# Handovers rebuilt around both norms of layer 0: eight tiles for the squares, separate homes for the second norm's output and the first projection, other waits, other order of splits

### Which function is being tuned?

```python
def reference(x, p, ...):
    for i in range(DEPTH):
        ...                                   # attention of layer i -> mix
        x = layer_norm(DEEPNORM_ALPHA * x + mix, ln_g[i, 0], ln_b[i, 0])
        if i % 2 == 0:
            ff = swiglu(x, ffn_w_gu[i // 2], ffn_w_down[i // 2])
        else:
            ff = moe_swiglu(x, ...)
        x = layer_norm(DEEPNORM_ALPHA * x + ff, ln_g[i, 1], ln_b[i, 1])
        x = x + (p[i] @ ple_w_proj[i]) * jax.nn.sigmoid(x @ ple_w_gate[i])
    return x
```

### What does the change do?

`sq` becomes eight buffers; VectorE adds the squares 4 and 5, and 6 and 7, and `variance` makes six products. The second norm writes its output to `xn_hi` and `xn_lo` rather than to `x_hi` and `x_lo`; the embedding's first half is copied out of the banks by ScalarE in the last round of down, and its second half takes banks 4 to 7, with weights in `e_hi` and `e_lo`, split in the last step of down. The lag between the first two chunks is set for each phase: 0 for gu and gate0, 4 for q1. The third chunk of gu and of gate0 is split into buffers of its own (`ws_hi`, `ws_lo`). The first chunk of the next phase is split ahead of the norm, the second one inside it. The wait for all of gu's results moves from the first chunk of down to the second. In gate0 the split of the new x is made tile by tile, one step behind, and q1's first chunks wait for two fewer drained banks.

```diff
-LAG = 3
+LAG = {"q0": 3, "gu": 0, "gate0": 0, "q1": 4}
+SPARED = ("gu", "gate0")
...
+def spared(name, i, j):
+    return name in SPARED and isinstance(i, int) and i == 0 and j == 2
...
+        xn_hi = at("xn_hi", [P, KD, SEQ], R32, G + 68 * KB)
+        xn_lo = at("xn_lo", [P, KD, SEQ], R32, G + 32 * KB)
+        ws_hi = at("ws_hi", [P, KD * P], R32, G + 52 * KB)
+        ws_lo = at("ws_lo", [P, KD * P], R32, G + 56 * KB)
+        e_hi = at("e_hi", [P, 4 * 256], R32, work0)
+        e_lo = at("e_lo", [P, 4 * 256], R32, work0 + 16 * KB)
+        proj_first = at("proj_first", [P, 4, SEQ], F32, work0 + 24 * KB)
+        def embed_split(name, j):
+            if name == "ple0":
+                c = slice(CH - 512 + j // 2 * 256, CH - 256 + j // 2 * 256)
+                return w_hi[j % 2][:, c], w_lo[j % 2][:, c]
+            c = slice(j * 256, (j + 1) * 256)
+            return e_hi[:, c], e_lo[:, c]
...
-        sq = [at(f"sq{i}", [P, SEQ], F32, G + (58 + 2 * i) * KB) for i in range(2)]
-        rstd = at("rstd", [P, SEQ], F32, G + 62 * KB)
+        sq = [at(f"sq{k}", [P, SEQ], F32, G + (52 + 2 * k) * KB) for k in range(KD)]
+        rstd = at("rstd", [P, SEQ], F32, G + 84 * KB)
...
-                        free_of(DRAINED[name])
-                        if name == "gate0":
-                            pe.wait_ge(proj_out, 1)
-                        for k in range(KD + LAG):
-                            if k in (0, LAG):
-                                weights(q, k // LAG)
+                        free_of(DRAINED[name] - (2 if ahead else 0))
+                        lag = LAG[name]
+                        for k in range(KD + lag):
+                            if k == 0:
+                                weights(q, 0)
+                            if k == lag:
+                                weights(q, 1)
...
-                            for c, kk in ((0, k), (1, k - LAG)):
+                            for c, kk in ((0, k), (1, k - lag)):
...
-                    if name == "gate0" and i == 0 and j == 2:
-                        pe.wait_ge(proj_out, 2)
+                    hi, lo = (ws_hi, ws_lo) if spared(name, i, j) else (w_hi[j % slots], w_lo[j % slots])
...
-                for k in range(KD):
-                    pe.wait_ge(squared, KD * n + k + 1)
-                    pe.matmul(bank[MEAN_BANK[n] + 1][:, :], mean_f[:, :], sq[k % 2][:, :], start=k == 0, stop=k == KD - 1
-                              ).then_inc(var_done, 1)
+                for k in (0, 1, 2, 3, 4, 6):
+                    if k < 4:
+                        pe.wait_ge(squared, KD * n + k + 1)
+                    else:
+                        pe.wait_ge(paired, 2 * n + k // 2 - 1)
+                    mm = pe.matmul(bank[MEAN_BANK[n] + 1][:, :], mean_f[:, :], sq[k][:, :], start=k == 0, stop=k == 6)
+                mm.then_inc(var_done, 1)
...
-                    free_of(DRAINED["proj0"])
-                elif j == 2:
-                    pe.wait_ge(centred, 2 * KD)
-                elif j == 3:
-                    pe.wait_ge(std_ready, 2)
+                    pe.wait_ge(proj_out, 1)
                 weights(BASE[name] // RAW, j)
-                s, c = embed_place(name, j)
+                hi, lo = embed_split(name, j)
                 for k in range(KP):
-                    w = slice(c + k * P, c + (k + 1) * P)
-                    mm = mm3(bank[EMBED_BANK[name] + j][:, :], w_hi[s][:, w], w_lo[s][:, w],
+                    w = slice(k * P, (k + 1) * P)
+                    mm = mm3(bank[4 + j][:, :], hi[:, w], lo[:, w],
...
-            def down_step(q, i, j, last):
+            def down_step(q, i, j):
                 weights(q, j)
+                if j == 1 and isinstance(i, int):
+                    pe.wait_ge(drained, DRAINED["down"])
...
-            pe.wait_ge(drained, DRAINED["down"])
-            quads(pe, "down", down_step)
+            first_down = BASE["down"] // RAW
+            for j in range(RAW):
+                down_step(first_down, 0, j)
+            with pe.Fori(1, COUNT["down"] // RAW) as i:
+                for j in range(RAW):
+                    down_step(first_down + i, i, j)
             mean(1)
             embed_tile("proj0", 0)
             variance(1)
             for j in range(1, RAW):
                 embed_tile("proj0", j)
-            tiles("gate0", x_hi, x_lo, arriving=KD)
-            tiles("q1", x_hi, x_lo, arriving=2 * KD)
+            tiles("gate0", xn_hi, xn_lo, arriving=KD)
+            tiles("q1", x_hi, x_lo, arriving=2 * KD, ahead=1)
...
+                    if isinstance(q, int) and spared(name, q - BASE[name] // RAW, c):
+                        act.wait_ge(raw_loaded[c], 16 * (q + 1))
+                        act.copy(ws_hi[:, 0:n], raw[c][:, 0:n]).then_inc(hi_ready, 1)
+                    else:
+                        split_hi(q + c // RAW, c % RAW, n)
...
+                        next_hi("gu", 0, BASE["ple0"] - 1)
+                    elif name == "down" and last:
+                        for c in range(RAW):
+                            embed_hi("proj0", c)
+                        next_hi("gate0", 0, BASE["proj0"] - 1)
+                    else:
                         ahead(name, q, j, last)
+                    if name == "down" and isinstance(i, int) and j == 0:
+                        project_out()
...
-            def project_out(j):
-                act.wait_ge(chunk_done, BASE["proj0"] + 2 * j + 2)
-                for s in range(2):
-                    op = act.copy(proj[:, 4 + 2 * j + s, :], bank[2 * j + s][:, :])
+            def project_out():
+                act.wait_ge(chunk_done, BASE["down"])
+                for k in range(4):
+                    op = act.copy(proj_first[:, k, :], bank[4 + k][:, :])
                 op.then_inc(proj_out, 1)
...
+                    act.activation((x_hi, xn_hi)[n][:, k, :], x_exact[:, k, :], ACT.Identity, bias=b).then_inc(shifted, 1)
...
-                    act.wait_ge(chunk_done, BASE["proj0"])
-                    embed_hi("proj0", 0)
                 for k in range(KD):
                     act.wait_ge(centred, KD * n + k + 1)
-                    if k >= 2:
-                        act.wait_ge(var_done, KD * n + k - 1)
-                    act.activation(sq[k % 2][:, :], x_exact[:, k, :], ACT.Square).then_inc(squared, 1)
-                    if n == 1 and k in (3, 5, 7):
-                        embed_hi("proj0", (k - 1) // 2)
+                    act.activation(sq[k][:, :], x_exact[:, k, :], ACT.Square).then_inc(squared, 1)
                 if n == 0:
-                    next_hi("gu", 0, BASE["ple0"])
                     next_hi("gu", 1, BASE["ple0"])
                 if n == 1:
-                    next_hi("gate0", 0, BASE["proj0"])
+                    next_hi("gate0", 1, BASE["proj0"])
                 if n == 2:
                     ahead("proj1", BASE["proj1"] // RAW, 0, False)
-                act.wait_ge(var_done, KD * (n + 1))
+                act.wait_ge(var_done, n + 1)
                 act.wait_ge(consts, CONSTS)
                 act.activation(rstd[:, :], bank[MEAN_BANK[n] + 1][:, :], ACT.Ln, bias=eps[:, 0:1]).then_inc(std_ready, 1)
                 act.wait_ge(std_ready, n + 1)
                 act.activation(rstd[:, :], rstd[:, :], ACT.Exp, scale=-0.5).then_inc(rstd_ready, 1)
-                if n == 1:
-                    project_out(0)
-                    affine_tile(n, 0)
-                    affine_tile(n, 1)
-                    affine_tile(n, 2)
-                    next_hi("gate0", 1, BASE["gate0"])
-                    affine_tile(n, 3)
-                    affine_tile(n, 4)
-                    project_out(1)
-                    affine_tile(n, 5)
-                    affine_tile(n, 6)
-                    affine_tile(n, 7)
-                else:
-                    for k in range(KD):
-                        affine_tile(n, k)
+                for k in range(KD):
+                    affine_tile(n, k)
...
-                        embedded_hi(0)
-                        embedded_hi(1)
+                        second_early("q1")
                     act.activation(sig[:, 4 * i + j, :], bank[j][:, :], ACT.Sigmoid).then_inc(gated, 1)
+                    if 4 * i + j:
+                        embedded_hi(4 * i + j - 1)
                 quads(act, name, step, peel=True)
-                if layer == 0:
-                    embedded_hi(2)
-                    second_early("q1")
-                    for k in range(3, KD):
-                        embedded_hi(k)
+                embedded_hi(KD - 1)
...
+                        split_lo(BASE["gu"] // RAW, 0, SIZE["gu"])
+                    elif name == "down" and last:
+                        for c in range(RAW):
+                            embed_lo("proj0", c)
+                        split_lo(BASE["gate0"] // RAW, 0, SIZE["gate0"])
...
-                if n == 1:
-                    embed_lo("proj0", 0)
                 dve.wait_ge(mean_done, n + 1)
```

(70 more changed lines are left out.)

### Where does the old version spend its time?

The page is one execution under the profiler, slowest core; times in us unless marked ns, Lnnn a source line. Parts: engine busy times, 40 slices in busy tenths (PEclk is TensorE's granted clock), DMA queues, the critical chain, the costliest instruction groups (busy, mean ns, idle before and its releaser), DMA issues.

```text
span 1312.4 us, 16779 instructions
## 1 busy us (share of the span) xinstructions
PE 1242.6 (95%) x6093; PEld 1032.3 (79%) x6094; DVE 654.5 (50%) x857; ACT 538.4 (41%) x723; POOL 53.5 (4%) x67
## 2 busy tenths in 40 slices
PE   7999999999999999999999999999978899999768
PEld 6889998578888887887678789987667788877557
DVE  5334544633333332322753345535575676677874
ACT  3225442442233322111632223322665565676742
POOL 0000000000000000000000000000001211131000
PEclk9999999999999999999999999999988999999979
DMA  6331122323333333330334653122397697789851
GB/s 194 97 97 49 49 65 60 101 80 96 96 96 97 97 115 107 92 88 21 111 93 87 67 100 50 49 82 71 108 332 250 207 331 238 250 294 323 286 225 56
DMA packets 199015, 174.12 MB, mean 133 GB/s; under 512 B 7601, under 2 KB 163313, under 8 KB 198961
## 3 DMA queue, kind: packets, MB, share of 16 engines
q1 hardware_dynamic: 195264, 160.01, 41.6%
q0 software_dynamic: 3120, 11.27, 2.3%
q10 hardware_dynamic: 576, 2.10, 0.4%
HBM read 164.19 MB, written 9.18 MB: 132 GB/s over the span
## 4 chain that ended last, share of the span: by engine, by line
PE 85%; DVE 5%; issue 3%; ACT 3%; DMA 3%; ACTq 0%; SPq 0%; DVEq 0%; POOLq 0%
PE bank L775 25%; PE bank L776 25%; PE bank L777 25%; DMA raw<-moe_w_down 2%; PE bank L1163 2%; PE bank L1164 2%; DVE w_lo L1797 2%; PE bank L869 1%; PE bank L1205 1%; PE bank L1139 1%; DVE x_exact L1915 1%; ACT w_hi L1650 1%; PE bank L1092 1%; PE bank L958 0%; PE bank L962 0%
## 5 line engine op out<-in xcount | busy, mean ns | idle before, releaser
L1797 DVE TENSOR_TENSOR w_lo<-raw,w_hi 128x1024 fp32r<-128x1024 f32 (+4 forms) x212 | 289.7, 1377 | 182.9 <-ACT w_hi L1321 131.4
L775 PE MATMUL bank<-x_hi,w_hi 128*128 128x512 f32 x672 | 264.6, 394 | 11.5 <-DVE w_lo L1797 4.5
L777 PE MATMUL bank<-x_hi,w_lo 128*128 128x512 f32 x672 | 262.7, 391 | 0.0
L776 PE MATMUL bank<-x_lo,w_hi 128*128 128x512 f32 x672 | 262.6, 391 | 0.0
L1321 ACT CAST w_hi<-raw 128x1024 fp32r<-128x1024 f32 (+3 forms) x133 | 143.1, 1076 | 214.5 <-PE bank L777 214.5
L775 PEld LDWEIGHTS bank<-x_hi,w_hi 128*128 128x128 f32 x672 | 126.8, 189 | 44.1 <-DVE w_lo L1797 7.3
L775 PE MATMUL bank<-w_hi,x_hi 128*128 128x256 f32 (+2 forms) x448 | 148.9, 332 | 12.5 <-issue 6.7
L777 PEld LDWEIGHTS bank<-x_hi,w_lo 128*128 128x128 f32 x672 | 126.7, 189 | 26.5
L776 PEld LDWEIGHTS bank<-x_lo,w_hi 128*128 128x128 f32 x672 | 126.7, 189 | 25.6
L776 PE MATMUL bank<-w_lo,x_hi 128*128 128x256 f32 (+2 forms) x448 | 146.1, 326 | 0.0
L777 PE MATMUL bank<-w_hi,x_lo 128*128 128x256 f32 (+2 forms) x448 | 146.1, 326 | 0.0
(11 more groups left out here) (344 smaller groups left out, 1873.7 us busy)
## 6 DMA issues: line engine op xcount, KB each, us to landing
raw<-ffn_w_gu SPq DMA_DIRECT2D x44, 512.0 KB, 3.8
raw<-moe_w_gu SPq DMA_DIRECT2D x24, 768.0 KB, 7.2
raw<-a_w_qkv SPq DMA_DIRECT2D x24, 512.0 KB, 3.8
raw<-moe_w_gu SPq DMA_DIRECT2D x32, 384.0 KB, 6.0
raw<-moe_w_down SPq DMA_DIRECT2D x16, 768.0 KB, 7.4
raw<-ffn_w_down SPq DMA_DIRECT2D x16, 704.0 KB, 4.5
raw<-kvf_w SPq DMA_DIRECT2D x16, 512.0 KB, 6.7
ring<-moe_w_down SPq DMA_DIRECT2D x16, 512.0 KB
```

The source lines that it names most:

```text
L775: pe.matmul(o, s_hi, m_hi, start=start, stop=False, skip_group_check=True)
L776: pe.matmul(o, s_hi, m_lo, start=False, stop=False, skip_group_check=True)
L777: return pe.matmul(o, s_lo, m_hi, start=False, stop=stop, skip_group_check=True)
L1797: return dve.tensor_tensor(dst, a, b, ALU.subtract)
```

### How fast was the old version?

| what | value |
|---|---|
| time, median of 3 runs | 1316.91 us (1315.0 to 1319.22) |
| the profiled execution: its own time | 1314.12 us |
| the profiled execution: its span | 1312.4 us |
| PE (TensorE) busy | 1242.6 us, 95% of the span |
| DVE (VectorE) busy | 654.5 us, 50% |
| ACT (ScalarE) busy | 538.4 us, 41% |
| mean granted TensorE clock | 0.982 of full speed |
| chain that ended last | PE 85%, DVE 5%, issue 3%, ACT 3%, DMA 3% |

### What was expected?

TensorE, busy 1242.6 of 1312.4 us, sets the time, so gains come only at phase borders: 4.3 + 3 + 4 + 4 + 0.7 = 16 us, or 1301 us, range 1296 to 1308.

### Did it help?

Change in run time: -1.4%.

| what | before | after |
|---|---|---|
| time, median of 4 runs | 1317.49 us (1315.0 to 1319.22) | 1298.72 us (1295.92 to 1303.61) |
| span of the profiled execution | 1312.4 us | 1294.2 us |
| PE busy | 1242.6 us, 95% | 1229.3 us, 95% |
| mean granted clock | 0.982 | 0.985 |

The ratio after to before is 0.9864, with a 95% interval of 0.9842 to 0.9886: about 18.8 us off. Forecast were 1301 us, with 1296 to 1308.

The account below looks back on a forecast made before the run.

Parts of the forecast that it names:

- First norm and gu: Border from the first norm into gu: an earlier scaling (2.5 us) and lag 0 (about 1.8 us) together give 4.3 us.
- the scaling starts 2.5 us sooner: First norm: one split taken ahead, squares that don't wait and six variance products instead of eight start the scaling 2.5 us sooner.
- its way to the other side: Added pair sums and splits hold VectorE and ScalarE; two norms and q1's start lose 2 us each: 1320 us; slower, chance 0.03.
- lag 0: Start of gu: both first chunks use each arriving tile, so x_lo waits no longer leave nine products over; about 1.8 us.
- Down: Start of down: the 3.2 us wait for the last h tile falls behind the first chunk; about 3 us gained.
- Second norm: Second norm and what follows: two variance products less, no bank copies between affine tiles, and lag 0 give about 4 us.
- Start of q1: Two 4 us windows at q1's start hold 10 and 9 products, partly at clock 0.76; nearly all goes: 4 us.
- seven of eight tiles are ready when gate0 ends: Start of q1: the reason given why nearly all the loss in its two slow windows goes, 4 us.
- Third norm: Third norm: fewer variance products give about 0.7 us.

### Why the prediction came out right in its total, and where its steps were off

The prediction named five borders between phases and added 16 us; the two traces show 18.2 us at these five borders and nothing elsewhere. The main cause of the measured outcome is that TensorE, which sets the time, waits and slows less at them and makes two products fewer at each norm: 3.75 us at the first norm and the start of gu, 3.49 at the start of down, 4.69 at the second norm and the start of gate0, 4.73 at the start of q1, 1.59 at the third norm. TensorE is busy 95% of the span before and after, so the busy share alone would have shown nothing. The Trainium skill, in Perfetto Trace Analysis, section Identifying the Most-Contended Engine, warns that the share of matmul busy time is not a good measure of how close a kernel is to its limit; the 95% on both sides agree.

**First norm and gu: forecast 4.3 us, measured 3.75, by other steps.** One step failed: "the scaling starts 2.5 us sooner". It starts 0.47 us sooner. The norm itself shrank by 2.24 us (11.17 to 8.93 us from centring to scaling): 1.03 by the pair sums and 0.56 by the eight tiles, as told at the third norm, and 0.65 that were not tried apart; by the trace before, the root waited on ScalarE behind two weight casts until 249.54 us, though its products had ended at 248.92. But the norm began 1.77 us later: the early split of gu's first chunk waits for weights that land at 237.45, and VectorE, which works through its list in order, held o0's last addition behind it. With that one instruction moved behind the addition, the addition starts at 238.02 instead of 239.69 and the second silu of gu comes 1.66 us sooner. The prediction had splits that hold up the engines only as its way to the other side, two norms and q1's start losing 2 us each; it came at one place, ahead of the mean. The Trainium skill, in TensorE: Matmul & The Clock Gate, section Architectural detail: the array is 16× 32×32, not 1× 128×128, says that the queues of VectorE and ScalarE are strictly first in, first out; the 1.66 us agree.

The other step here, lag 0 (the second chunk begins together with the first, not three tiles behind) for "about 1.8 us", was right in size and incomplete in its condition. With lag 3 put back 1.93 us are lost at gu and 1.95 at gate0. But with lag 0 and the third chunk in the first chunk's buffers, 3.38 and 2.12 us are lost, and with both put back 3.30 and 1.97. The lag pays only if the third chunk has buffers of its own: with lag 0 the first two chunks end almost together, and a third chunk that shares the first one's buffer then waits for its split. At gu the own buffers gave a further 1.4 us: without them, by ScalarE's list, the third chunk's late cast holds up the first silu and with it the fourth chunk's cast. The prediction did not price them. So 3.28 us were gained behind the scaling, 1.5 more than forecast, and 2.0 us less ahead of it: that the sum of the two terms is near is luck.

**Down: forecast 3, measured 3.49 us.** The wait of 3.2 us for the last h tile is gone from TensorE's waits, and ScalarE's idle time ahead of the cast of down's third chunk is 3.50 us shorter. This border was not undone on the chip; the two traces alone show it.

**Second norm: forecast 4, measured 4.69 us.** The norm gave 1.59 us and the start of gate0 3.10 us, of which about 2 hang on lag and own buffers together. The other 1.1 us appear in the traces with the copies out of the banks and a split of 1.22 us gone from between the tiles; they were not tried apart.

**Start of q1: forecast 4, measured 4.73 us.** The reason given was that seven of eight tiles are ready when gate0 ends. VectorE's list shows six: the last two low parts start at 674.03 us, behind q1's first product at 670.13. That the early tiles are needed is shown: with only the late order of the split put back, the stretch takes 74.85 us, against 70.88 in the changed kernel and 75.61 before. That they suffice is not: before, TensorE waited 2.6 us there until gate0's last bank had been read, and in the changed kernel this bank is read from 672.64 us on. So the narrower wait for drained banks, which the prediction left out here, is needed too by the two traces (some 3.2 us, an estimate); neither it nor the lag of 4 was put back alone.

**Third norm: forecast 0.7, measured 1.59 us.** This term was mis-sized: it counted the products alone as fewer and not what they wait for. With the pair sums taken away the norm takes 9.96 us instead of 8.93, so these are worth 1.03; the remaining 0.56 us to the 10.52 of before belong to the eight tiles, in which no square waits for a free buffer: the eight products took 7.71 us before and 7.15 with eight tiles.

### What carries over to other kernels?

Where every engine works through its list in order, work taken ahead is free only if its inputs are there: put a split whose weights may still be on their way behind the instruction that the next stage waits for, not ahead of it. When two waits end at nearly the same moment, taking away one gives nothing; find the second (here the buffer behind the lag) before pricing the first. When one of them is put back alone, the loss is not its share: at gate0 1.95 and 2.12 us alone were 1.97 together. Place a gain border by border, by the start of the same instruction in both traces; it is good to 0.1 us here, where spans of single runs differ by some 4 us.

### What did the runs show of the hardware?

A variance product of 128x512 in float32 takes 0.89 us (eight in 7.15 us in a row), where the split products follow each other every 0.227 us, so 3.9 times as long. The Trainium skill, in FP8 and Floating Point Precision, section TensorE Precision Notes, says that true float32 goes through the array in four passes; the measured ratio agrees. One pair sum of 0.61 us on VectorE saves one such product; without the pair sums a norm took 1.03 us longer.

The granted clock fell to 0.76 and 0.81 in the two windows of the kernel before in which q1 starts, behind one wait of 2.6 us. From 686.4 to 689.3 us products followed each other at 0.43 us in place of 0.23, at the lower of the two levels (1.2 against 2.4 GHz): about 1.4 us lost, by an estimate of seven products with 0.2 us each. With the late split put back into the changed kernel it stayed at 1.00, though TensorE waited 3.2 us there, in three pieces of at most 1.5 us. Two products of the chain before, one at either level, and the second of the two windows:

```profile
686.79 0.43 PE bank L775
690.35 0.23 PE bank L775
```

```profile
688.00:692.00 4.00, 4.00 (x15) 3.23 (x15) 2.34 (x4) 0.00 (x0) 0.00 (x0) 0.81 0.45 131
```

Single executions with the same instructions behind the third norm took 386.4 to 390.9 us there, the four from 388.2 us up on one chip; what makes this difference stays open.
